# A decoder layer with eight delta net heads: four heads' chunks and the attention heads' output products change place

### What is the reference?

```python
def gated_delta_rule_chunked(q, k, v, g, beta):
    """S_t = exp(g_t) S_{t-1} (I - beta_t k_t k_t^T) + beta_t v_t k_t^T ; o_t = S_t q_t."""
    ...
    a_mat = lower + jnp.eye(C, dtype=f32)
    u = lax.linalg.triangular_solve(a_mat, v_beta, left_side=True, lower=True, unit_diagonal=True)
    w = lax.linalg.triangular_solve(a_mat, k_beta * jnp.exp(g)[..., None], ...)
    def step(S, inp):
        q_c, k_c, u_c, w_c, g_c, qk_c = inp
        v_new = u_c - jnp.einsum('bhcd,bhde->bhce', w_c, S)
        o = jnp.einsum('bhcd,bhde->bhce', q_c * jnp.exp(g_c)[..., None], S) + jnp.einsum('bhij,bhje->bhie', qk_c, v_new)
        g_last = g_c[..., -1]
        S = S * jnp.exp(g_last)[..., None, None] + jnp.einsum('bhcd,bhce->bhde', k_c * ..., v_new)
        return S, o

def mixing_block(h, mem, w_in, ..., w_out):
    ...
    o_gdn = (rms_norm(o_gdn, gdn_norm_w) * jax.nn.silu(z)).reshape(B, T, GDN_WIDTH)
    ...
    o = jnp.concatenate([o_gdn, o_sb, o_mem], axis=-1).astype(h.dtype)
    return o @ w_out

def reference(x, mem, ...):
    h = layer_norm(x, ln_emb_w, ln_emb_b)
    for l in range(DEPTH):
        mix = mixing_block(h, mem, ...)
        h = layer_norm(DEEPNORM_ALPHA * h + mix, ln1_w[l], ln1_b[l])
        ffn = peer_ffn(h, peer_wq[l], peer_keys1[l], peer_keys2[l], peer_u[l], peer_v[l])
        h = layer_norm(DEEPNORM_ALPHA * h + ffn, ln2_w[l], ln2_b[l])
    return h
```

### Which lines change?

The step-by-step products of heads 0 to 3 (eleven "hops" for all four heads at once) move from rounds 0 to 3 into inverse steps 5, 6 and 7, in PSUM bank 1 and in a slot of their own that holds one chunk of keys, of key ends, the states and the new values. Their keys come from HBM a chunk at a time. The w_out products of all eight attention heads move into steps 0 to 6. Four rounds are left, for heads 4 to 7. The output norms of heads 0 to 3 are in round 0, those of heads 4 to 7 behind the rounds, together, and with them the w_out products of heads 4 to 6. The inverse products use bank 2 alone, where they used 2 and 5. The load ring has three slots, and value units have two that they take in turn. The diff, cut to its core:

```diff
-VALUE_UNITS = [(U_V, 0), (U_V, 1), (U_V, 2), (U_Q, 0), (U_Q, 1), (U_V, 3), (U_Q, 2), (U_Q, 3), (U_V, 4), (U_Q, 4),
-               (U_Q, 5), (U_V, 5), (U_Q, 6), (U_Q, 7), (U_V, 6), (U_Z, 0), (U_Z, 1), (U_Z, 2), (U_Z, 3), (U_V, 7)]
-VALUE_UNITS += [(U_Z, _n) for _n in range(4, GH)] + [(U_W, _head) for _head in MIXED]
+IN_STEP = [[(U_Q, 1), (U_Q, 2), (U_W, MIXED[0])], [(U_Q, 3), (U_Q, 4), (U_W, MIXED[1])], [(U_Q, 5), (U_Q, 6), (U_W, MIXED[2])],
+           [(U_Q, 7), (U_W, MIXED[3]), (U_W, MIXED[4])], [(U_Z, 0), (U_Z, 1), (U_Z, 2), (U_W, MIXED[5])],
+           [(U_Z, 3), (U_Z, 4), (U_Z, 5), (U_W, MIXED[6])], [(U_Z, 6), (U_Z, 7), (U_W, MIXED[7])], []]
+VALUE_UNITS = [(U_V, 0), (U_V, 1), (U_Q, 0), (U_V, 2), (U_Q, 1), (U_Q, 2), (U_V, 3), (U_W, MIXED[0])]
+for _h in range(1, GH):
+    _rows = [item for item in IN_STEP[_h] if item[0] != U_W]
+    VALUE_UNITS += _rows + [(U_V, _h + 3)] * (_h + 3 < GH) + [item for item in IN_STEP[_h] if item[0] == U_W]
+VALUE_UNITS += [(U_W, _head) for _head in MIXED[GH:]]
...
-VALUE_RING = RAW - 1
-OWN_SLOT = RAW - 1
+VALUE_RING = RAW - 3
+OWN_SLOT, EARLY_SLOT, V_SLOT = RAW - 1, RAW - 2, RAW - 3
+V6_HALF = ORDER[VALUE_AT[U_V, GH - 2]] % 2
...
-CHUNKS_OF = {h: 4 * (h // 4) for h in range(GH - 2)}
-CHUNKS_OF.update({6: 5, 7: 6})
-ROUNDS = [[(h, i - first) for h, first in CHUNKS_OF.items() if 0 <= i - first < TB] for i in range(max(CHUNKS_OF.values()) + TB)]
-FINISHED = [[h for h, n in some if n == LAST] for some in ROUNDS]
-GROUPS = [some for some in FINISHED if some]
+HALF = GH // 2
+HOPS = [("new", 0), ("state", 0)] + [(kind, n) for n in range(1, TB) for kind in ("rest", "new", "state")][:-1] + [("out", LAST)]
+ROUNDS = [[(h, n) for h in range(HALF, GH)] for n in range(TB)]
...
-HEAD_BANK, QK_BANK = (2, 5, 7, 4, 0, 1, 2, 5), (0, 1)
-MIXED_IN_ROUND = [[MIXED[5]], [MIXED[6]], [MIXED[7]], [], [], [0, 1], [2], [3], [], [4, 5, 6]]
-assert MIXED_EARLY + [head for some in MIXED_IN_ROUND for head in some] + [LAST_MIXED] == MIXED
+EARLY_BANK, QK_BANK = 1, 3
+HEAD_BANK = {4: 2, 5: 0, 6: 6, 7: 7}
+MIXED_IN_ROUND = [[], [0], [1], [2, 3]]
...
+            def load_early():
+
+                core.wait_split(sp, unit(5, V))
+                load_chunk(sp, early_end, "key_ends", 0, s_early_ends_in)
+                load_chunk(sp, early_key, "keys", 1, s_early_keys_in)
 
             def load(*units):
                 for c in units:
@@ -1850,14 +1860,13 @@
             sp.dma_start(core.keys[:, :, :], dram["peer_keys"].rearrange("p (s k) -> p s k", s=2)).then_inc(core.s_keys, 16)
             sp.dma_start(core.ln1_columns[:, :, :].rearrange("p i k -> p (i k)"), dram["ln1_columns"]).then_inc(core.s_ln1, 16)
             mixed = [unit(head, U_W) for head in MIXED]
-            load(*range(VAL0 + RAW + 1, unit(GH - 1, V)))
-            load(unit(4, Z), unit(5, Z), unit(GH - 1, V), unit(6, Z), unit(7, Z), mixed[0], mixed[1])
-            load_keys(0)
-            load(*mixed[2:6])
-            load_keys(1)
-            load(*mixed[6:9], Q0, Q0 + 1, mixed[9], Q0 + 2, mixed[10], Q0 + 3, Q0 + 4)
-            load(mixed[13], mixed[11], mixed[14], mixed[12], mixed[15])
-            load(*range(Q0 + 5, Q_EARLY))
+            load(*range(VAL0 + RAW + 1, unit(6, V) + 1))
+            load_early()
+            load(*range(unit(6, V) + 1, mixed[6]))
+            load_keys()
+            load(*range(mixed[6], mixed[12]))
+            load(mixed[12], mixed[13], mixed[14], mixed[15], *range(Q0, Q_EARLY - 2))
+            load(*range(Q_EARLY - 2, Q_EARLY))
...
+            def hop(i):
+
+                kind, n = HOPS[i]
+                if kind == "rest":
+                    pe.wait_ge(s_e_state, HALF * n)
+                    pe.wait_ge(s_early_keys_in, 16 * n)
+                    for h in range(HALF):
+                        mm = pe.matmul(EARLY_PS[:, h, :], early_key[:, h, :], early_state[:, h, :], start=True, stop=True)
...
+                elif kind == "new":
+                    if n:
+                        pe.wait_ge(s_e_rest, HALF * n)
+                    else:
+                        pe.wait_ge(s_conv[Q], 1)
+                        pe.wait_ge(s_xt, 2 * HALF)
+                        pe.wait_ge(s_v_beta, HALF)
+                    for h in range(HALF):
+                        mm = pe.matmul(EARLY_PS[:, h, :], chunk(inv_t_of(h), n), chunk(values_of(h), n), start=True, stop=True)
+                    mm.then_inc(s_e_new_mm, 1)
+                elif kind == "state":
+                    pe.wait_ge(s_e_new, n + 1)
+                    pe.wait_ge(s_early_ends_in, 16 * (n + 1))
+                    for h in range(HALF):
+                        mm = pe.matmul(EARLY_PS[:, h, :], early_end[:, h, :], early_new[:, h, :], start=True, stop=True)
+                    mm.then_inc(s_e_state_mm, 1)
+                else:
+                    pe.wait_ge(s_e_new, TB)
+                    pe.wait_ge(s_q_run, 1)
+                    pe.wait_ge(s_qk_t, HALF)
+                    for h in range(HALF):
+                        pe.matmul(o_ps(h), core.exp_run[:, h, :], early_state[:, h, :], start=True, stop=False)
+                        mm = pe.matmul(o_ps(h), core.decay_le[:, h, :], early_new[:, h, :], start=False, stop=True)
+                        if h == HALF - 1:
+                            mm.then_inc(s_o_mm, HALF)
...
                 mm.then_inc(s_prod_mm, 1)
-                if h == GH - 1:
-                    turn_gates()
                 fill(fills[0])
                 if h == QUERIES_TURNED:
                     turn_queries()
+                if h == EARLY_STEP + 1:
+                    square_sums()
+                if h >= EARLY_STEP:
+                    hop(4 * (h - EARLY_STEP))
+                if h == GH - 1:
+                    turn_gates()
                 pe.wait_ge(s_prod, 2 * h + 1)
                 for n in range(TB):
-                    mm = pe.matmul(chunk(bank[:, 5, :], n), chunk(prod, n), chunk(xt, n), start=True, stop=True)
+                    mm = pe.matmul(chunk(bank[:, 2, :], n), chunk(prod, n), chunk(xt, n), start=True, stop=True)
                 mm.then_inc(s_xt_mm, 1)
                 fill(fills[1])
+                if h >= EARLY_STEP:
+                    hop(4 * (h - EARLY_STEP) + 1)
                 pe.wait_ge(s_x, 3 * h + 3)
                 for n in range(TB):
                     mm = pe.matmul(quarter(bank[:, 2, :], n, 0), quarter(low_t, n, 1), quarter(inv, n, 0), start=True, stop=True)
                 mm.then_inc(s_prod_mm, 1)
-                if h == GH - 1:
-                    query_keys(range(4))
                 fill(fills[2])
+                if h >= EARLY_STEP:
+                    hop(4 * (h - EARLY_STEP) + 2)
                 turn_values(h)
                 pe.wait_ge(s_prod, 2 * h + 2)
                 for n in range(TB):
-                    mm = pe.matmul(quarter(bank[:, 5, :], n, 1), quarter(prod, n, 0), quarter(inv, n, 1), start=True, stop=True)
+                    mm = pe.matmul(quarter(bank[:, 2, :], n, 1), quarter(prod, n, 0), quarter(inv, n, 1), start=True, stop=True)
                 mm.then_inc(s_xt_mm, 1)
-                if h == GH - 1:
-                    square_sums()
                 fill(fills[3])
+                if EARLY_STEP <= h < GH - 1:
+                    hop(4 * (h - EARLY_STEP) + 3)
...
                     pe.matmul(chunk_ps(h), chunk(inv_t_of(h), n), chunk(values_of(h), n), start=True, stop=True).then_inc(s_v_mm, 1)
-                for h in FINISHED[i - 1] if i else ():
-                    turn_outputs(h)
+                if i == 0:
+                    query_keys()
+                    turn_outputs(range(HALF))
                 fill(next(here))
                 for h, n in ROUNDS[i]:
...
+            turn_outputs(range(HALF, GH - 1))
+            turn_outputs([GH - 1])
+            fill([(head, U_W, pair) for pair in range(PAIRS) for head in range(HALF, GH - 1)])
+            for d in range(DB):
...
+            def early_new_values(n):
+                act.wait_ge(s_e_new_mm, n + 1)
+                act.activation(early_new, EARLY_PS, ACT.Copy).then_inc(s_e_new, 1)
...
-                done = FINISHED[i - 1] if i else []
-                if done:
-                    norm(done)
+                if i == 0:
+                    norm(range(HALF))
                 for h, n in ROUNDS[i]:
...
-                for h in done:
-                    apply_gate(h)
-                if FINISHED[i]:
-                    measure(FINISHED[i])
+                if i == 0:
+                    for h in range(HALF):
+                        apply_gate(h)
+                    for h in range(HALF, GH):
+                        scale_keys(h)
...
-            norms()
-            query_scale()
             for i in range(len(ROUNDS)):
                 advance(i)
-                if i in (0, KEYS_MET):
-                    for h in range(4 * (i > 0), 4 * (i > 0) + 4):
-                        scale_keys(h)
+            measure(range(HALF, GH))
```

(119 more changed lines are left out.)

71 lines of the change are left out of this document (37 added, 34 removed).

### Where does the old version spend its time?

The page is one execution under the profiler, slowest core; times in us unless marked ns, Lnnn a source line. Parts: engine busy times, 40 slices in busy tenths (PEclk is TensorE's granted clock), DMA queues, the critical chain, the costliest instruction groups (busy, mean ns, idle before and its releaser), DMA issues. The chain is left out here.

```text
span 1013.3 us, 9956 instructions; the slowest of 8 cores (997.7 to 1013.3 us)
## 1 busy us (share of the span) xinstructions
PE 763.6 (75%) x3550; PEld 494.3 (49%) x3550; DVE 607.9 (60%) x1200; ACT 246.9 (24%) x550; POOL 226.9 (22%) x197
## 2 busy tenths in 40 slices
PE   2899999998989899999999899743535343443445
PEld 2686677777878466767565699310101010110111
DVE  5974466663367353455344376858685858585566
ACT  4586345452223111221111220201010101010000
POOL 1000112211033200000000038433534343435200
PEclk9999999999989999999999999976757576757767
DMA  9827466865421334563999959999999999999994
GB/s 293 289 84 242 80 177 180 246 161 163 173 83 63 79 136 182 207 234 134 333 344 336 343 177 328 323 331 345 345 321 346 341 333 339 344 341 331 338 344 166
DMA packets 54193, 252.19 MB, mean 249 GB/s; under 512 B 14560, under 2 KB 18944, under 8 KB 25600
## 3 DMA queue, kind: packets, MB, share of 16 engines
q0 software_dynamic: 18432, 134.23, 38.7%
q1 hardware_dynamic: 31536, 113.92, 33.9%
q10 hardware_dynamic: 4176, 3.41, 2.5%
HBM read 243.66 MB, written 7.88 MB: 248 GB/s over the span
## 5 line engine op out<-in xcount | busy, mean ns | idle before, releaser
L2520 PE MATMUL bank<-w_raw,mixes 128*64 128x512 f32 x144 | 90.8, 782 | 107.8 <-ACT mixes L2578 80.0
L425 PE MATMUL bank<-act_hi,w_hi 128*128 128x512 f32 x352 | 144.4, 410 | 0.9 <-PEq L257 0.9
L425 PE MATMUL bank<-act_lo,w_hi 128*128 128x512 f32 x352 | 140.2, 398 | 0.0
L425 PE MATMUL bank<-act_hi,w_lo 128*128 128x512 f32 x352 | 139.9, 397 | 0.0
L2520 PEld LDWEIGHTS bank<-w_raw,mixes 128*64 128x64 f32 x144 | 23.4, 178 | 175.7 <-ACT mixes L2578 91.5
L2675 DVE SCALAR_TENSOR_TENSOR act_hi_raw<-act_hi_raw,h 128x2048 f32<-128x2048 f32 x28 | 64.1, 2291 | 48.8 <-DMA act_hi_raw<-in_peer_u,expert 48.7
L2520 PE MATMUL bank<-w_hi_raw,mixes 128*64 128x512 f32 x56 | 39.3, 852 | 51.4 <-ACT mixes L2578 36.1
L425 PEld LDWEIGHTS bank<-act_hi,w_hi 128*128 128x128 f32 x352 | 67.1, 190 | 17.9 <-issue 4.8
L425 PEld LDWEIGHTS bank<-act_lo,w_hi 128*128 128x128 f32 x352 | 67.2, 191 | 14.3 <-issue 1.3
L425 PEld LDWEIGHTS bank<-act_hi,w_lo 128*128 128x128 f32 x352 | 66.8, 190 | 14.8 <-issue 0.2
L2739 POOL DMA_INDIRECT w_raw<-in_peer_v,expert x36 | 53.8, 1496 | 78.0 <-DVE acc L2691 36.1
(11 more groups left out here) (382 smaller groups left out, 1441.2 us busy)
## 6 DMA issues: line engine op xcount, KB each, us to landing
w_raw<-in_w_out SPq DMA_DIRECT2D x13, 1024.0 KB, 16.7
w_raw<-in_w_mem_kv SPq DMA_DIRECT2D x8, 1024.0 KB, 11.3
w_raw<-in_w_keys SPq DMA_DIRECT2D x8, 1024.0 KB, 9.9
w_raw<-in_w_queries SPq DMA_DIRECT2D x8, 1024.0 KB, 11.3
w_raw<-in_w_att SPq DMA_DIRECT2D x8, 1024.0 KB, 14.5
w_raw<-in_w_values SPq DMA_DIRECT2D x8, 1024.0 KB, 8.5
w_raw<-in_w_delta_queries SPq DMA_DIRECT2D x8, 1024.0 KB, 6.3
w_raw<-in_w_delta_gates SPq DMA_DIRECT2D x8, 1024.0 KB, 8.9
```

Source lines behind the costliest of these rows:

```text
L425: mm = pe.matmul(out, w, x, start=(m == 0), stop=(m == SPLIT_MM - 1))
L2520: mm = pe.matmul(bank[0:OWN, 4 + d, :], mixes[:, e % RING, :], cols(V_PLACES[e % V_SLOTS][0], d), start=False, stop=(e == STEPS - 1))
```

### How long did it take before?

| what | before |
|---|---|
| median of 3 executions | 1013.52 us (1012.27 to 1015.73) |
| profiled execution, its own time | 1015.02 us |
| span of its slowest core (core 3) | 1013.3 us |
| spans of all eight cores | 997.7 to 1013.3 us |
| TensorE (PE) busy, share of the span | 763.6 us, 75% |
| VectorE (DVE) busy | 607.9 us, 60% |
| ScalarE (ACT) busy | 246.9 us, 24% |
| mean granted TensorE clock, core 3 | 0.883 |
| bytes moved by DMA | 252.19 MB, mean 249 GB/s |
| inverse steps, by the trace | from about 346 to 507 us |
| rounds, to the product of the last head | 507.0 to 566.0 us |

### What was predicted before the run?

TensorE was taken to bound the kernel where the change acts. Losses of 13.4 us plus 1.5 us of waits less 9.7 us gave +5 us, taken as +3 us: 1016.5 us, range 1006 to 1023 us.

### Faster or slower?

Change in run time: +2.2%.

The changed kernel takes 1034.89 us (median of 4 executions, 1033.81 to 1037.16), the kernel before, run beside it, 1014.62 us (4 executions, 1012.27 to 1016.19). The ratio is 1.0216, with a 95% interval from 1.0194 to 1.0238: about 20 us slower. Forecast were 1016.5 us in a range of 1006 to 1023 us.

The account below looks back on a forecast made before the run.

Parts of the forecast that it names:

- the waits for transfers: Load ring cut from five slots to three: three gate units in step 4 come late, 1.5 us of waits.
- The rule that work only moves: Inverse steps and rounds: TensorE bounds both, moved products keep their number, so only time TensorE now loses can be gained.
- The sum of the prediction: Whole change: 13.4 us of new losses plus 1.5 us of waits less 9.7 us of old losses, +5 us.
- The output norm of heads 0 to 3: Round 0: the norm sits ahead of the state copies on VectorE and costs about 4 us.
- The tail: End of the stage: four heads measured, normed and turned together with nothing to fill TensorE, about 4 us idle.
- The clock loss: Behind the gap in the tail: three w_out heads and folds may run at the lower clock, about 4 us.
- 13.4 us of losses: New rounds and tail: about 4 us each for norm, idle tail and lower clock, plus 1.4 us ahead of the last product.
- credited with 9.7 us: Old rounds: 59 us long with about 49 us of work at full clock, so about 9.7 us lost that could be gained.
- Step 7 did not shrink: Step 7, relieved of three w_out heads, might shrink; in the case for a faster kernel it ends some 5 us earlier.
- the direction (slower): Whole kernel: slower was given a chance of 0.47, within 0.3% 0.26, faster 0.27.
- The way to the other side: Rounds and tail: full clock, transfers in time, 8 us lost against 9.7, shorter step 7: about 1006.5 us; chance of faster 0.27.

### Why was the prediction wrong?

**Main cause of the measured outcome.** The changed kernel issues its loads on SyncE in an order in which loads that must wait stand ahead of w_out units that TensorE needs sooner. TensorE waits 20.3 us for w_out in the inverse steps of the slowest core (15.3 to 22.7 us over the eight), 14.0 us of it in one place, where 2 MB of keys and their wait stand ahead of the unit, and the products behind these waits ran at half clock, another 6.4 us. With nothing but the loads put in another order the changed kernel took 1009.50 us instead of 1034.89 us, and no wait for w_out was left.

**The step that failed: the waits for transfers.** The prediction charged 1.5 us for them. It looked at when slots of the ring come free, found three gate units in step 4 at risk, took the time from issue to landing from the page, and then charged less than that order suggested, without a reason. The waits for gates were indeed small (2.5 us on the slowest core, 0.7 to 6.2 us over the eight). It did not read the order in which SyncE issues, though the diff shows it: the key loads stand ahead of the w_out unit of step 5 and wait for the very projection after which that unit is used. The term measured 20.3 us for w_out and 2.5 us for gates, with 6.4 us of clock behind them.

**The rule that work only moves held, once the loads came in time.** The prediction said that TensorE bounds the stage and that moving products from the rounds to the steps changes their place, not their number, so only TensorE's losses count. The rounds and tail fell from 59.2 to 37.4 us, 21.8 us; the steps grew by 45.5 us, and with the loads in the better order only by 25.1 us (148.4 to 173.5 us). From the first product of the steps to the product of the last head that kernel needs 222.1 us on core 0 against 219.3 us before: 2.8 us more (1.9 us as a mean of the eight cores). The sum of the prediction had said 5 us more, with 1.5 us of waits for gates in it, where this kernel has about 5. So by the traces the moved products gain nothing, but they don't cost the 20 us either.

**The terms in rounds and tail, one by one.** The output norm of heads 0 to 3, which in the changed kernel stands ahead of the state copies in round 0, was charged 4 us: TensorE waited 1.9 us there. The tail was charged 4 us of idle time: it waited 1.15 us before the outputs of heads 4 to 7 were turned (kernel after, core 0, with the waits in brackets):

```profile
548.66 0.46 PE L1997 MATMUL bank<-ident,pre_v 64*128 64x64 f32 x4 [1.92 <-DVE pre_v L2262]
...
552.39 2.07 PE L2055 MATMUL bank<-late_values,inv_t 128*128 128x128 f32 x8 [0.68 <-DVE late_values L2361]
554.39 1.98 PE L1920 MATMUL bank<-w_raw,o_heads 128*64 128x512 f32 x4
...
572.89 0.86 PE L1997 MATMUL bank<-ident,pre_v 64*128 64x64 f32 x4 [1.15 <-DVE pre_v L2262]
573.76 5.37 PE L1920 MATMUL bank<-act_lo_raw,o_heads 128*64 128x512 f32 x24
```

The clock loss, charged with 4 us for the three w_out heads of the tail, did not come there: their 24 records took 5.37 us, full clock. A smaller one came in rounds 0 and 1 (2.07 us for products that take 1.20 us, 1.98 us for a pair that takes 1.08 us). In all the prediction charged the new rounds and tail with 13.4 us of losses. The trace of core 0 has 37 - 32.3 = 4.7 us idle, and a mean clock of 0.91 over 32.3 us of work makes about 2.9 us more (an estimate): 7.6 us. The old rounds were credited with 9.7 us; in the same way they have 59 - 54.1 = 4.9 us idle and, at 0.94, about 3.2 us of clock: 8.1 us. So the rounds lose about as much as before, and not 3.7 us more. Step 7 did not shrink, though three w_out heads left it: 11.7 us before, 11.5 us after, with 2.9 us idle instead of 0.4 us. Of the 5 us that the sum came to, 3.7 us were from these terms, which measured about nothing. Only the 1.5 us for transfers pointed at the real cause, so that the direction (slower) was right is in the main luck.

**Not seen at all: the gain in attention.** The diff also moves one copy of ScalarE ahead of a wait in the attention stage. The prediction doesn't speak of it. It took 5.4 us out of that stage, and alone on the kernel before it gave a ratio of 0.9932 (0.9909 to 0.9955). By the medians the order of the loads, with its clock, costs 1034.89 - 1009.50 = 25.4 us, and all the rest of the change gains 0.3% (ratio 0.9971, 0.9949 to 0.9993). That rest is, by the trace of core 0, 5.4 us gained in attention and 2.8 us lost in the delta net stage. So the small gain that is left comes from the swap in attention. Whether that swap alone is faster than the whole change with its loads in the better order is not shown, as the two intervals touch; nothing shows that the moved products add a gain. That the 2.8 us are idle time in step 7 and the gate waits, less what was saved elsewhere, is read from the traces; no run isolates them.

**The way to the other side.** As the strongest reason for a faster kernel the prediction named transfers in time, full clock through rounds and tail, and a step 7 some 5 us shorter, about 1006.5 us. With the transfers put in time it was 1009.5 us, but step 7 took 11.4 us against 11.7 us before, and the 5.4 us of the attention swap, which it did not name, are more than the whole gain.

### What carries over to other kernels?

When work is moved earlier, its loads move too: read the queue that issues them entry by entry, and ask of each entry what it waits for and who stands behind it. An entry that waits for the compute engine's current work should stand behind every load that this engine needs next. The DMA share tells a blocked queue from a full one only when it is read ahead of the wait and in it: here 0.20 and then 0.91, while the mean of the steps was 0.54, and 0.57 in the kernel that had no such waits. Moving a load has its own price: with the w_out unit of step 5 alone put ahead of the keys, its wait fell by 7.1 us, and the waits for gates rose by 3.1 us (means of the eight cores). And read the whole diff, small hunks outside the theme too: here a swap of two lines gained 5.4 us in its stage, while the restructuring, with its loads in time, lost 2.8 us in its own.

### What did the runs show of the hardware?

Waits as short as 2 to 3 us were followed by products at half clock. The engine had been idle just before. After a wait of 2.94 us sixteen records took 6.61 us instead of 3.65 us (granted clock 0.54 in 427 to 434 us), after one of 3.41 us eight took 3.68 us instead of 1.94 us (0.50 in 461 to 467 us), and after one of 13.97 us the same eight took the same 3.68 us. In these three cases a long wait thus cost no more clock than a short one. A wait of 1.92 us in round 0 and a shorter one of 0.68 us were followed by eight records in 2.07 us instead of 1.20 us, while the 24 records behind a wait of 1.15 us in the tail ran at full clock. So three waits of 20.3 us in sum cost 26.7 us, of which the two short ones, 6.35 us, cost 11.05 us.

The loads of w_out themselves were not slow. From the page after, the DMA issues (KB each, median us from issue to landing):

```profile
w_raw<-in_w_out SPq DMA_DIRECT2D x12, 1024.0 KB, 6.7
...
w_raw<-in_w_delta_gates SPq DMA_DIRECT2D x8, 1024.0 KB, 12.5
```

A w_out unit landed 6.7 us after its issue, in the kernel before 16.7 us, where most of them were loaded while the DMA engines were full (share 1.02 in step 7, 0.99 in the rounds). A gate unit took 12.5 us, and 8.9 us before. The median of a w_out unit's landing got better while the kernel waited more for it: that time begins only when the blocked entry is issued, so it does not show such a wait.
